# Four more convolution taps per tile on TensorE in three tiles, tap chains in PSUM, later reciprocals, an earlier scan

**Profiler page.** The page is one execution under the profiler, slowest core; times in us unless marked ns, Lnnn a source line. Parts: engine busy times, 40 slices in busy tenths (PEclk is TensorE's granted clock), DMA queues, the critical chain, the costliest instruction groups (busy, mean ns, idle before and its releaser), DMA issues. The chain is left out here.

```text
span 1626.5 us, 23203 instructions
## 1 busy us (share of the span) xinstructions
PE 1583.8 (97%) x8268; PEld 1252.9 (77%) x8268; DVE 905.5 (56%) x1453; ACT 718.9 (44%) x1117; POOL 713.3 (44%) x406
## 2 busy tenths in 40 slices
PE   8879999999999999999999999999999999999998
PEld 7546688888888887666788888888887777888776
DVE  7777646545541123556466766621176764677765
ACT  6423444444342224434255555533335653445542
POOL 4423244443454444454343444454444543335531
PEclk9989999999999999999999999999999999999999
DMA  7321223323333333344323332333341554224551
GB/s 255 96 66 54 66 85 110 102 86 96 103 93 114 103 104 104 95 128 137 117 72 99 103 99 85 100 117 103 106 133 43 156 152 130 96 80 117 152 146 52
DMA packets 60653, 173.07 MB, mean 106 GB/s; under 512 B 11297, under 2 KB 11425, under 8 KB 60577
## 3 DMA queue, kind: packets, MB, share of 16 engines
q1 hardware_dynamic: 59040, 167.73, 33.9%
q10 hardware_dynamic: 1536, 4.33, 0.8%
HBM read 141.08 MB, written 2.10 MB: 88 GB/s over the span
## 5 line engine op out<-in xcount | busy, mean ns | idle before, releaser
L714 POOL TENSOR_TENSOR w_lo<-raw,w_hi 128x1024 fp32r<-128x1024 f32 x252 | 610.6, 2432 | 689.5 <-ACT w_hi L798 689.3
L1949 PE MATMUL banks<-xs_hi,w_hi 128*128 128x512 f32 (+2 forms) x1488 | 592.0, 398 | 5.2 <-DVE xs_lo L1597 1.6
L1951 PE MATMUL banks<-xs_hi,w_lo 128*128 128x512 f32 (+2 forms) x1488 | 577.0, 388 | 0.0
L1950 PE MATMUL banks<-xs_lo,w_hi 128*128 128x512 f32 (+2 forms) x1488 | 576.9, 388 | 0.0
L798 ACT ACTIVATE w_hi<-raw 128x1024 fp32r<-128x1024 f32 x255 | 263.7, 1052 | 232.3 <-PE banks L1951 194.1
L1949 PEld LDWEIGHTS banks<-xs_hi,w_hi 128*128 128x128 f32 x1488 | 280.1, 188 | 87.7 <-issue 30.5
L1951 PEld LDWEIGHTS banks<-xs_hi,w_lo 128*128 128x128 f32 x1488 | 280.1, 188 | 58.5
L1950 PEld LDWEIGHTS banks<-xs_lo,w_hi 128*128 128x128 f32 x1488 | 280.6, 189 | 52.4 <-issue 0.5
L1949 PE MATMUL banks<-hid_hi,w_hi 128*128 128x512 f32 x352 | 136.9, 389 | 0.0
L1950 PE MATMUL banks<-hid_lo,w_hi 128*128 128x512 f32 x352 | 136.9, 389 | 0.0
L1951 PE MATMUL banks<-hid_hi,w_lo 128*128 128x512 f32 x352 | 136.9, 389 | 0.0
(11 more groups left out here) (278 smaller groups left out, 1949.2 us busy)
## 6 DMA issues: line engine op xcount, KB each, us to landing
raw<-wstream SPq DMA_DIRECT2D x255, 512.0 KB, 3.6
swap_c<-prob_c SPq DMA_DIRECT2D x256, 64.0 KB, 2.0
swap_f<-prob_f SPq DMA_DIRECT2D x88, 80.0 KB, 2.1
swap_m<-prob_m SPq DMA_DIRECT2D x64, 64.0 KB, 2.0
x<-xT SPq DMA_DIRECT2D x4, 512.0 KB, 10.0
out<-pt SPq DMA_DIRECT2D x8, 256.0 KB, 2.0
memx<-memT SPq DMA_DIRECT2D x4, 256.0 KB, 4.9
ws_sb<-wsT ACTq DMA_DIRECT2D x2, 512.0 KB, 4.4
```

Source lines behind the costliest of these rows:

```text
L714: nc.gpsimd.tensor_tensor(w_lo[s][:].rearrange("p k c -> p (k c)"), raw[s][:], w_hi[s][:].rearrange("p k c -> p (k c)").bitcast(f32), SUB) ...
L1949: MM(dst, w_hi[slot][:, k, :], hi, start=start, stop=False)
L1950: MM(dst, w_hi[slot][:, k, :], lo, start=False, stop=False)
L1951: return MM(dst, w_lo[slot][:, k, :], hi, start=False, stop=stop)
```

**Timings so far.**

| what | value |
|---|---|
| time before, median of 3 (lowest to highest) | 1626.54 us (1624.13 to 1627.46) |
| profiled execution: its own time / its span | 1628.33 us / 1626.5 us |
| TensorE products busy over the span | 1583.8 us (97%) |
| VectorE, ScalarE, GpSimd busy | 905.5, 718.9, 713.3 us |
| stretch 48 to 116 us (layer 0, scores to outputs): TensorE, VectorE busy of 68 us | 52.87, 52.25 us |
| granted TensorE clock in that stretch, and from 116 to 200 us | 0.90, 1.00 |
| stretch 560 to 690 us (start of layer 1): TensorE busy of 130 us | 126.51 us |

**Reference program.**

```python
def causal_dwconv(x, w, b):            # width 31 in block 0
    ...
def conformer_conv(u, b_glu, w_dw, b_dw, ln_g, ln_b):
    u = u + b_glu
    a, gate = jnp.split(u, 2, axis=-1)
    v = a * jax.nn.sigmoid(gate)
    v = causal_dwconv(v, w_dw, b_dw)
    v = layernorm(v, ln_g, ln_b)
    return jax.nn.silu(v)

def memory_attention(q, mem_k, mem_v):
    ...
    logits = jnp.einsum("bshd,bmhd->bhsm", qh, kh) * (HEAD_DIM ** -0.5)
    p = jax.nn.softmax(logits, axis=-1)
    o = jnp.einsum("bhsm,bmhd->bshd", p, vh)

# block 0: mix = conformer_conv(...); block 1: mix = forgetting_attention(q, k, v, cum_logf)
#   cum_logf = cumsum(log_sigmoid(f_logit))
# both:    x = x + concat([mix, memory_attention(...)]) @ w_out;  x = x + conv_ffn(rmsnorm(x))
```

**Change tried.**

`PE_TAPS` goes from 16 to 20 in tiles 0, 1 and 2, so VectorE does 11 instead of 15 taps of each of them. The even chain of tile 2 and the odd chain of tile 1 lie in PSUM banks instead of SBUF; in tile 1 the last odd tap writes straight into `conv`. The outputs of the layer 0 memory attention go to other banks (6 and 3), and the semaphore waits follow. The reciprocals of layer 0 come one step k later, after the tap of that step. The first transpose of layer 0 moves from step (6, 2) to (5, 5). In layer 1 the gate logarithms and the scan move from unit 10 into unit 9, and the first output product and its eviction by some steps later.

```diff
--- before.py
+++ after.py
@@ -28,7 +28,7 @@
 CW = 31
 Q = 32
 NQ = P // Q
-PE_TAPS = (16, 16, 16, 16, 16, 24)
+PE_TAPS = (20, 20, 20, 16, 16, 24)
 DVE_TAPS = tuple(CW - n for n in PE_TAPS)
 ROOT_BITS = float(0x5F3759DF)
 ROOT_SCALE = -1.0 / 8192
@@ -74,13 +74,13 @@
 ATT_FIRST = 9
 STEP = 6
 A_AT = [divmod(16 + 7 * i // 2, KT) for i in range(8)]
-A_TURNED = ((6, 2), (7, 1))
+A_TURNED = ((5, 5), (7, 1))
 A_OUT = ((6, 5), (7, 5))
 B_AT = [divmod(3 * KT + 6 * i, KT) for i in range(8)]
 B_AT += [divmod(11 * KT + 40 * p // 3 + q, KT) for p in range(MT) for q in (0, 3, 6, 10)]
 B_TURNED = ((9, 1), (11, 4))
-B_OUT = ((9, 4), (12, 0))
-B_DOWN = ((9, 6), (12, 2))
+B_OUT = ((9, 7), (12, 0))
+B_DOWN = ((10, 2), (12, 2))
 TK = TM // NQ
 L2_UNITS = IN2_UNITS + KT
 UNITS = U_IN2 + 2 * L2_UNITS
@@ -494,7 +494,7 @@
         (SP_A, SP_YA, SP_F0, SP_Q, SP_KV, SP_YF, SP_F1, SP_C0, SP_YC0, SP_C1, SP_C1_LAST, SP_YC1) = range(12)
         XF_A, XF_O0, XF_Q, XF_KV, XF_O1, XF_C = range(6)
 
-        att_m0 = mem_attention("m0", qm0, mem_kv0, vm0, pt_m[0:2], lambda p: (o_down, p + 1), (paired[0], (), bank[2:4][::-1]))
+        att_m0 = mem_attention("m0", qm0, mem_kv0, vm0, pt_m[0:2], lambda p: (o_down, p + 1), (paired[0], (), (bank[6], bank[3])))
         att_m1 = mem_attention("m1", qm1, mem_kv1, vm1, pt_m[2:4], lambda p: (o_down, 2 + p + 1), paired)
         att_f = attention(
             "fox", N_FOX, True,
@@ -1536,26 +1536,26 @@
 
             def conv_taps(t, first, end):
 
-                even = {0: bank[7], 1: bank[7], 3: bank[2], 4: bank[2]}.get(t, chain[0])
+                even = (bank[7], bank[7], bank[2], bank[2], bank[2], chain[0])[t]
+                odd = bank[6] if t == 1 else chain[1]
                 for tap in range(first, min(end, DVE_TAPS[t])):
-                    c = (even, chain[1])[tap % 2][:]
+                    c = (even, odd)[tap % 2][:]
                     window, weight = glu[:, t, tap:tap + T], col("w_dw_a", t * CW + tap)
                     if tap < 2:
                         own.did(V.tensor_scalar(c, window, weight, None, MUL))
                     else:
                         dve.wait_ge(dve_did, own.n - 1)
-                        own.did(V.scalar_tensor_tensor(out=c, in0=window, scalar=weight, in1=c, op0=MUL, op1=ADD))
+                        to = conv[:, t, :] if t == 1 and tap == DVE_TAPS[t] - 2 else c
+                        own.did(V.scalar_tensor_tensor(out=to, in0=window, scalar=weight, in1=c, op0=MUL, op1=ADD))
                     if tap == DVE_TAPS[t] - 1:
                         own.wait()
-                        own.link(V.tensor_tensor(conv[:, t, :], even[:], chain[1][:], ADD))
+                        own.link(V.tensor_tensor(conv[:, t, :], even[:], conv[:, t, :] if t == 1 else odd[:], ADD))
 
             for j in range(2 * MT):
                 t = j // 2 - 1
                 ahead = a_steps(j, 0) + a_steps(j, 1) if j in (2, 4) else []
                 for i in ahead:
                     maxima(att_m0, i)
-                if j == 8:
-                    dve.wait_ge(o_down, 2)
                 if j >= 2 and j % 2 == 0:
                     own.wait()
                     glu_product(t)
@@ -1568,7 +1568,7 @@
                         turned_mem(att_m0, A_TURNED.index((j, k)))
                     if t >= 0:
                         conv_taps(t, at, at + 1)
-                    for i in a_steps(j, k):
+                    for i in a_steps(*divmod(KT * j + k - 1, KT)):
                         inverses(att_m0, i)
                 if 8 <= j < 12:
                     conv_finish(j - 8)
@@ -1660,8 +1660,6 @@
                     scaled(vst[t % 2][:], u)
 
             for j in range(B_UNITS):
-                if j == F_UNIT + 2:
-                    gate_logs()
                 for k in range(KT):
                     for i in b_steps(j, k):
                         maxima(*b_block(i))
@@ -1674,7 +1672,9 @@
                             turned_fox(fox_pair(i, QT), 1)
                         if fox_pair(i, QT + 3) is not None:
                             out_down(att_f, fox_pair(i, QT + 3))
-                    if (j, k) == (F_UNIT + 2, 4):
+                    if (j, k) == (F_UNIT + 1, 5):
+                        gate_logs()
+                    if (j, k) == (F_UNIT + 1, 7):
                         gate_sums()
                     if (j, k) in B_TURNED:
                         turned_mem(att_m1, B_TURNED.index((j, k)))
@@ -2310,11 +2310,11 @@
                 unit(U_GLU + j, U_GLU + j, before=before, freed=xs_free if j == 2 * MT - 1 else None, wait_acc=j >= 3,
                      dst=bank[6] if j == 2 else None)
                 if j == 7:
-                    pe.wait_ge(o_down, 1)
+                    pe.wait_ge(o_down, 2)
                 if 7 <= j < 12:
                     conv_fold(j - 7)
                 if j == 6:
-                    pe.wait_ge(at_exp, 2 * att_m0.n)
+                    pe.wait_ge(o_down, 1)
                 if 6 <= j < 11:
                     conv_parts(j - 6)
             pe.wait_ge(acc_free, U_MEM1)
```

**After the run.** Change in run time: -0.82%.

The median went from 1626.12 us (four runs, 1624.13 to 1627.46) to 1612.74 us (four runs, 1611.91 to 1613.19). The ratio is 0.9918, 95% interval 0.9901 to 0.9935: 13.4 us faster. The profiled executions differ by more (spans 1626.5 and 1611.4 us), because that of before lay 2.2 us above its median and that of after 0.5 us above its own.

The account below looks back on a forecast made before the run. TensorE was taken to bound the kernel, almost all of it fixed work; 1626.5 less 10 us net in layer 0 and 2.9 us in layer 1 gave 1613.5 us, range 1607.5 to 1620.

Parts of the forecast that it names:

- The step through VectorE's order: Layer 0 memory attention: following the program order puts the first output at about 83 us instead of 95.11.
- Net of the added products: Layer 0: 12 us earlier second output, against 3.3 us of added products, 1.1 already inside the 12; net 10 us.
- The exchange: Second pair, layer 0: starts when first transposes end; its 15.3 us chain shifts along, second wait grows 1.15 to about 2.
- The price on TensorE: One more group of 32 by 32 products in three tiles, a quarter of 4.46 us each, 3.3 us in all.
- Layer 1: Scan a unit earlier and later output take away most of TensorE's waits of 1.9 and 1.0 us: 2.9 us.
- Two sizes: VectorE some 8 us earlier from eight taps and reciprocal stalls removed; transposes also move ahead of the sixth unit's eviction.
- its 12: Layer 0: the second output moves from 110.47 to about 98 us, which is 12 us.
- The rival that would have made it slower: VectorE stands early at the transposes for the exchange, holding the next tile's gate and taps: 1630 us; slower 0.02.
- The dip of TensorE's clock: Layer 0: after the waits of 8.4 and 5.6 us the clock has dipped; the first output product takes 3.68 us.

**Why the prediction was right.**

The forecast was 1613.5 us with a range of 1607.5 to 1620; the time is 1612.74.

**The main cause, shown.** The kernel became 13.4 us faster because VectorE finished the first transposes of layer 0's memory attention 13.0 us earlier (82.02 instead of 95.05 us), while TensorE stood waiting for them; about 2 us of that were given back as added tap products, and 2.6 us came separately from two waits in layer 1. In all eight kernels traced, the second output product starts 14.9 to 15.4 us after the end of the first transposes, and the last tap product 61.0 us after that with 20 taps in the first three tiles and 58.8 us with 16. So the time that the transposes end goes straight through to the end of the convolution: 169.3 us before, 158.3 after, 11.0 us earlier.

**What makes up the 13.0 us.** Each part was undone by itself in the changed kernel. Counted from the start of tile 0's gate product on VectorE, which takes out differences between the profiles that lie ahead of every edit, the whole change moved the end of the transposes by 13.1 us and the undone parts moved it back by 5.8 us (16 taps again), 4.1 (reciprocals at their old place), 3.7 (transposes at their old place) and 1.0 us (chains in SBUF). The second output moved back by 5.5, 3.8, 3.4 and 0.9 us. Less the 2.2 us that the 16 taps save on TensorE behind it, that is 3.3, 3.8, 3.4 and 0.9 us; the times by the ratios got longer by 3.1, 3.7, 3.3 and 1.1 us. The 20 taps done alone on the kernel before brought 3.4 us. No single part carries the change; the taps are the largest shift on VectorE, but they pay 2.2 us on TensorE behind the second output, and so are worth no more than the reciprocals or the position. The four shifts add up to 14.6, not 13.1 us. One reason is in the traces: undoing the taps and undoing the reciprocals each bring back a delay of about 2 us by the same instruction of GpSimd (below), which the kernel before has once.

**The step through VectorE's order held.** The forecast followed VectorE's program order to the transposes and put the first output at about 83 us and the second at about 98; they start at 82.08 and 97.29. It reckoned with about 2 us of wait left in front of the second output; 1.92 are left. Net of the added products it gave layer 0 10 us; the last tap product starts 11.0 us earlier.

**The exchange held back what was forecast to be held back.** The forecast did not book all of the early waits, since the DMAs that exchange the second pair of heads start only when the first transposes end. The chain from there to the second output took 15.4 us before and 15.3 us after.

**The price on TensorE was right.** 1.1 us for each tile with four more taps was forecast; a tile's products took 4.46 us and now take 5.52.

**Layer 1.** 2.9 us were forecast for the earlier scan and the later output product. Undoing both together cost 2.6 us, and the waits of 1.9 us in front of scores and 1.0 us in front of the first output product came back; in the changed kernel 0.3 us and nothing remain at these places. Nothing later had covered them.

**Two sizes were off, and their errors partly cancelled.** The forecast counted about 8 us for eight taps (5.3 us) and reciprocal stalls and left about 4 us of its 12 to the earlier place of the transposes. Added up from VectorE's timelines of the two kernels, the 13.1 us are 5.3 us for eight taps, 3.1 us of work and waiting that now stand behind the transposes, some 3.8 us of delays by GpSimd, and only 0.7 us of shorter waits for ScalarE: five reciprocal stalls of 0.43 us went, but other waits ahead of the transposes grew from 1.36 to 2.79 us. The forecast put the delays at nothing and took the stalls as gained in full. These errors cancelled for the most part, and that the sum came so close is in part luck. The missing term is a collision. Timeline of VectorE in the kernel before, ahead of the first transposes:

```profile
61.75 2.76 DVE L1547 SCALAR_TENSOR_TENSOR chain<-glu,par,chain 128x512 f32<-128x512 f32 x1
...
73.09 1.36 DVE L1533 SCALAR_TENSOR_TENSOR glu<-glu,par,gate 128x512 f32<-128x512 f32 x1 [1.36 <-ACT gate L975]
...
85.94 2.20 DVE L1547 SCALAR_TENSOR_TENSOR chain<-glu,par,chain 128x512 f32<-128x512 f32 x1
```

Timeline of GpSimd in the kernel before, its subtractions of weights:

```profile
61.58 2.38 POOL L714 TENSOR_TENSOR w_lo<-raw,w_hi 128x1024 fp32r<-128x1024 f32 x1
...
71.53 2.38 POOL L714 TENSOR_TENSOR w_lo<-raw,w_hi 128x1024 fp32r<-128x1024 f32 x1
...
84.78 2.80 POOL L714 TENSOR_TENSOR w_lo<-raw,w_hi 128x1024 fp32r<-128x1024 f32 x1
```

Three instructions with both tensors in SBUF start inside a subtraction and end 0.5 to 0.6 us behind it: a tap of tile 0 and one of tile 1, which take 2.76 and 2.20 us instead of 0.74, and a gate product, 1.36 instead of 0.75. That is 4.1 us of delay; the changed kernel has 0.3 us left (its gate product of tile 1 takes 1.05 us). The difference is the 3.8 us. The first of them comes back when only the reciprocals are put back, whose stalls move the tap into the subtraction (2.77 us), and one like it when only the 16 taps are (2.52 us). The Trainium skill, in its page "SBUF — State Buffer", says in the section "Who interferes with whom" that a VectorE instruction with two inputs in SBUF contends with a GpSimd instruction that reads SBUF, and in the section "SBUF: two separate sides" that the one that starts first keeps the shared pair of ports for its whole length. The traces here agree: the delayed taps end 0.5 to 0.6 us behind the subtraction, and a tap of tile 1 with its second input in PSUM takes 0.74 us in the middle of one, where it took 1.95 us with that input in SBUF.

This is also why two of my expectations failed: I gave the reciprocals 1 to 2 us and the taps 0 to 2, and undoing them cost 3.7 and 3.1.

**The rival that would have made it slower did not come.** The forecast named one: VectorE reaches the transposes early, stands there until the first pair's exchange has landed, and so holds up the next tile. It did not stand there: the 16 DMAs of the first pair were issued from 65.66 us over 10.09 us, and the transposes began at 79.65.

**The clock.** The dip of TensorE's clock behind the long wait was seen beforehand but not priced separately. The first output took 3.68 us behind 8.37 us of wait, at a granted clock of 0.50 (95.2 to 98.6 us), and 1.94 us behind 1.44, at 1.00. The difference of 1.74 us does not come on top of the 13.2 us by which the second output moved, since the exchange ran beside the slow products: in the kernel before TensorE still waited 1.15 us for it afterwards.

**What to carry to other kernels.**

When one engine's waits are ended by another's in-order program, write down the one event that the waiting engine needs and charge every instruction ahead of it in that program: taps, stalls, delays by other engines and position made up the shift of 13 us here. Parts that are undone one at a time need not add up to the whole (14.6 against 13.1 us here), since two of them can bring back the same delay. Then look for the chain that starts at this event (here 15 us of exchange and transposes): it decides whether the next wait shrinks or merely moves along. A short stall on VectorE can cost several times its length if it pushes a two-input SBUF instruction behind a GpSimd one, so give such instructions an operand in PSUM, or a place where GpSimd is idle.

**What the runs showed of the hardware beyond what was expected.**

The clock behind waits differs with more than the wait's length. Behind 8.37, 5.54, 5.09 and 4.39 us the first output product took 3.68, 3.35, 3.61 and 3.68 us; behind 1.44, 1.98 and 2.39 us it took 1.94. The granted clock was 0.50 to 0.57 during the slow ones and 1.00 in the changed kernel. But in layer 1 a wait of 1.94 us in the profile of before was followed by slow products, and so was one of 1.86 us in the kernel before with the 20 taps alone, while a wait of 1.85 us at the same place, in the changed kernel with layer 1 put back, was not. Two stretches of the kernel before (columns as above, granted clock third from the right):

```profile
656.00:666.00 10.00, 9.57 (x42) 6.96 (x43) 5.43 (x7) 2.49 (x3) 5.02 (x2) 1.00 0.46 130
666.00:676.00 10.00, 8.06 (x34) 5.62 (x32) 5.13 (x10) 4.04 (x10) 3.41 (x3) 0.83 0.54 183
```

With the 20 taps alone, behind its wait:

```profile
665.00:668.00 3.00, 3.00 (x10) 1.86 (x8) 0.48 (x2) 0.81 (x4) 1.58 (x3) 0.50 0.63 217
```

The stretch with the same place in the changed kernel with layer 1 put back:

```profile
655.00:666.00 11.00, 9.04 (x46) 5.93 (x46) 7.62 (x15) 4.17 (x10) 4.38 (x5) 1.00 0.48 156
```

In the kernel before, products behind that wait were 0.43 us apart instead of 0.23 for seven steps, 7 x 0.20 = 1.4 us. The profiles differ by 1.8 us more than the medians (15.1 against 13.4 us), and this dip could be most of it; it is not shown, since the profile of the 20 taps alone has the dip too and lies at the median of its kernel. What decides between dip and no dip, these runs do not show.

The scan collides with GpSimd as well. Timeline of VectorE before:

```profile
663.86 2.64 DVE L1619 TENSOR_TENSOR_SCAN fl<-fl,fl 128x512 f32<-128x512 f32 x1
```

Timeline of VectorE after:

```profile
648.81 1.22 DVE L1619 TENSOR_TENSOR_SCAN fl<-fl,fl 128x512 f32<-128x512 f32 x1
```

Before, GpSimd's subtraction ran from 662.50 to 665.42 us, across the scan's start, and the scan took 2.64 us; after, the next subtraction began at 650.36, behind the scan's end, and it took 1.22. The transposes were not delayed: two took 2.37 us in the changed kernel while a subtraction ran from 79.30 to 81.69 us, and 2.36 us before, where none ran.
